# Expert passes written out, gathered columns scaled on ScalarE, and attention matmuls ordered by head pairs

### What does this kernel compute?

```python
def _even_mixer(h, positions, w_in, pool_w, pool_scale, w_out):
    proj = h @ w_in
    q, k, v, u = jnp.split(proj, [A_WIDTH, 2 * A_WIDTH, 3 * A_WIDTH], axis=-1)
    ...
    o_a = _dilated_mixture(q, k, v)          # softmax(q k^T / 8 + mask) v, per head
    o_b = _multiscale_pool(u, pool_w, pool_scale)
    return jnp.concatenate([o_a, o_b], axis=-1) @ w_out

def _swiglu(h, w_gate, w_up, w_down):
    return (jax.nn.silu(h @ w_gate) * (h @ w_up)) @ w_down

def _moe(h, router_w, w_gate, w_up, w_down):
    ...
    for e in range(N_EXPERTS):
        out = out + combine[:, e:e + 1] * _swiglu(t, w_gate[e], w_up[e], w_down[e])
```

### Which lines change?

The compiled loops over experts (on the loads' queue, TensorE, ScalarE and VectorE) become Python loops, so the passes are written out and every wait has a constant. ScalarE scales and shifts both groups of gathered columns; VectorE only makes the low part. In attention TensorE goes by pairs of heads: the scores of two heads, whose operands lie on the upper and the lower 64 rows, are issued alternately, as are the value matmuls, which write the upper and the lower 64 partitions of one bank. The scores of the next pair are issued after the transposes of the pair before.

```diff
--- before.py
+++ after.py
@@ -20,6 +20,7 @@
 FFN = 3584
 NB = FFN // N
 HEADS = 8
+PAIRS = HEADS // 2
 HD = 64
 ROT = 8
 POOLG = 4
@@ -684,7 +685,7 @@
                     sp.dma_start(target(m, kind), src).then_inc(slot_loaded[slot(m)], 16)
 
             expert_tiles(0, 0, None)
-            with sp.Fori(1, NE) as i:
+            for i in range(1, NE):
                 expert_tiles(i, i, i - 1)
             sp.wait_ge(table_ready, 1)
             n_extra = sp.value_load(tabi[0:1, 0:1], min_val=0, max_val=EXTRA_MAX)
@@ -849,39 +850,46 @@
                 wait_free(pe, name)
                 signal_filled(pe.matmul(bank(name)[:, 0:TOK], poolw[:, g, :], pooled[:, g % 2, :], start=True, stop=True), name)
 
-            def scores(h):
-                lo = HD * (h % 2)
-                q, k = qkT[lo:lo + HD, h // 2, :], qkT[lo:lo + HD, 4 + h // 2, :]
-                name = ("score", h)
-                wait_free(pe, name)
-                pe.matmul(bank(name)[:, 0:P], q[:, 0:P], k[:, 0:P], start=True, stop=True)
-                signal_filled(pe.matmul(bank(name)[:, P:3 * P], q[:, P:TOK], k[:, 0:TOK], start=True, stop=True), name)
+            def score_pair(pair):
+                qk = []
+                for h in (2 * pair, 2 * pair + 1):
+                    lo = HD * (h % 2)
+                    wait_free(pe, ("score", h))
+                    qk.append((qkT[lo:lo + HD, h // 2, :], qkT[lo:lo + HD, 4 + h // 2, :]))
+                for i, (q, k) in enumerate(qk):
+                    pe.matmul(bank(("score", 2 * pair + i))[:, 0:P], q[:, 0:P], k[:, 0:P], start=True, stop=True)
+                for i, (q, k) in enumerate(qk):
+                    name = ("score", 2 * pair + i)
+                    signal_filled(pe.matmul(bank(name)[:, P:3 * P], q[:, P:TOK], k[:, 0:TOK], start=True, stop=True), name)
 
             def weigh_values(pair):
 
                 name = ("pv", pair)
                 wait_free(pe, name)
-                for h in (2 * pair, 2 * pair + 1):
+                heads = (2 * pair, 2 * pair + 1)
+                for h in heads:
                     wait_emptied(pe, ("pt", h))
-                    lo = HD * (h % 2)
-                    v = [proj[:, t, 2 * N + h * HD:2 * N + (h + 1) * HD] for t in range(NT)]
-                    pe.matmul(bank(name)[lo:lo + HD, 0:TOK], v[0], pT[:, h % 4, 0:TOK], start=True, stop=False)
-                    mm = pe.matmul(bank(name)[lo:lo + HD, P:TOK], v[1], pT[:, h % 4, TOK:3 * P], start=False, stop=True)
+                v = [[proj[:, t, 2 * N + h * HD:2 * N + (h + 1) * HD] for t in range(NT)] for h in heads]
+                for i, h in enumerate(heads):
+                    pe.matmul(bank(name)[HD * i:HD * i + HD, 0:TOK], v[i][0], pT[:, h % 4, 0:TOK], start=True, stop=False)
+                for i, h in enumerate(heads):
+                    mm = pe.matmul(bank(name)[HD * i:HD * i + HD, P:TOK], v[i][1], pT[:, h % 4, TOK:3 * P], start=False, stop=True)
                 signal_filled(mm, name)
 
-            scores(0)
-            for h in range(HEADS + 2):
-                if h + 1 < HEADS:
-                    scores(h + 1)
-                if h % 2 == 0 and h // 2 < POOLG:
-                    pool_windows(h // 2)
-                if h % 2 == 1 and h // 2 < POOLG:
-                    mix_pooled(h // 2)
-                if 1 <= h <= HEADS:
-                    pe.wait_ge(normed, h)
-                    transposes(("pt", h - 1), [prob[:, (h - 1) % 2, i * P:(i + 1) * P] for i in range(3)])
-                if h >= 2 and h % 2 == 1:
-                    weigh_values((h - 2) // 2)
+            score_pair(0)
+            for pair in range(PAIRS + 1):
+                if pair < POOLG:
+                    pool_windows(pair)
+                if pair:
+                    for h in (2 * pair - 2, 2 * pair - 1):
+                        pe.wait_ge(normed, h + 1)
+                        transposes(("pt", h), [prob[:, h % 2, i * P:(i + 1) * P] for i in range(3)])
+                if pair + 1 < PAIRS:
+                    score_pair(pair + 1)
+                if pair < POOLG:
+                    mix_pooled(pair)
+                if pair:
+                    weigh_values(pair - 1)
             for g in range(POOLG):
                 wait_emptied(pe, ("mix", g))
             for n in range(2):
@@ -1135,7 +1143,7 @@
             gather(1)
             pe.wait_ge(table_ready, 1)
             n_extra = pe.value_load(tabi[0:1, 0:1], min_val=0, max_val=EXTRA_MAX)
-            with pe.Fori(0, NE - 1) as i:
+            for i in range(NE - 1):
                 expert(i)
             expert(NE - 1)
             with pe.If(n_extra > 0):
@@ -1405,13 +1413,12 @@
             def take_gathered(j, it=None):
 
                 name = ("mh", j)
-                if j == 0:
-                    wait_filled(act, name, it)
-                    for cc in range(4):
-                        ins = act.activation(heT[:, cc, :], bank(name, it)[:, cc * P:(cc + 1) * P], ACT.Identity,
-                                             bias=shift[:, 3, cc:cc + 1], scale=gain[:, 3, cc:cc + 1])
-                    signal_emptied(ins, name, it)
-                wait_emptied(act, name, it)
+                wait_filled(act, name, it)
+                for cc in range(4):
+                    c = 4 * j + cc
+                    ins = act.activation(heT[:, c, :], bank(name, it)[:, cc * P:(cc + 1) * P], ACT.Identity,
+                                         bias=shift[:, 3, c:c + 1], scale=gain[:, 3, c:c + 1])
+                hand_over(ins, name, it)
                 act.activation(LH[:, 4 * j:4 * j + 4, 0:P], heT[:, 4 * j:4 * j + 4, :], ACT.Copy).then_inc(lhs_hi, 1)
 
             def expert(it, begun, following):
@@ -1455,7 +1462,7 @@
                 take_gathered(j)
             act.wait_ge(table_ready, 1)
             n_extra = act.value_load(tabi[0:1, 0:1], min_val=0, max_val=EXTRA_MAX)
-            with act.Fori(0, NE - 1) as i:
+            for i in range(NE - 1):
                 expert(i, True, True)
             expert(NE - 1, True, False)
             with act.If(n_extra > 0):
@@ -2074,13 +2081,6 @@
 
             def take_gathered(j, it=None):
 
-                name = ("mh", j)
-                if j == 1:
-                    wait_filled(dve, name, it)
-                    for cc in range(4):
-                        c = 4 + cc
-                        ins = ts(heT[:, c, :], bank(name, it)[:, cc * P:(cc + 1) * P], gain[:, 3, c:c + 1], shift[:, 3, c:c + 1], ALU.mult, ALU.add)
-                    hand_over(ins, name, it)
                 if it is None:
                     dve.wait_ge(lhs_hi, lhs_count(("o", 2), 4) + j + 1)
                 else:
@@ -2155,7 +2155,7 @@
                 take_gathered(j)
             split_until(PARTS, 0)
             n_extra = dve.value_load(tabi[0:1, 0:1], min_val=0, max_val=EXTRA_MAX)
-            with dve.Fori(0, NE - 1) as i:
+            for i in range(NE - 1):
                 expert(i, True, True, i + 1, 0)
             first_extra = dve.value_load(tabi[0:1, 1:2], min_val=0, max_val=NE - 1)
             expert(NE - 1, True, False, first_extra, P)
```

### Where does the old version spend its time?

The page is one execution under the profiler, slowest core; times in us unless marked ns, Lnnn a source line. Parts: engine busy times, 40 slices in busy tenths (PEclk is TensorE's granted clock), DMA queues, the critical chain, the costliest instruction groups (busy, mean ns, idle before and its releaser), DMA issues.

```text
span 1768.3 us, 25833 instructions
## 1 busy us (share of the span) xinstructions
PE 1638.1 (93%) x8466; PEld 1360.8 (77%) x8466; DVE 1443.3 (82%) x1730; ACT 1120.5 (63%) x1321; POOL 102.1 (6%) x117
## 2 busy tenths in 40 slices
PE   8987999997988877699999999999999999999996
PEld 7766788885867676588788788788788788787885
DVE  3878888877573764699899899899898898998896
ACT  1554444444533422488788788788787887887784
POOL 0000000000350630000000000000000000000000
PEclk9988999998988888799999999999999999999998
DMA  9955889885412302199899899899899898998992
GB/s 347 321 191 192 309 310 308 318 301 167 134 57 63 129 2 72 67 362 381 307 363 378 307 369 365 309 376 363 314 370 361 316 375 323 351 372 303 360 368 100
DMA packets 215795, 489.85 MB, mean 277 GB/s; under 512 B 10300, under 2 KB 11816, under 8 KB 215720
## 3 DMA queue, kind: packets, MB, share of 16 engines
q1 hardware_dynamic: 213096, 482.80, 75.8%
q0 software_dynamic: 1152, 4.19, 0.7%
q10 hardware_dynamic: 1472, 1.89, 0.3%
HBM read 487.81 MB, written 1.05 MB: 276 GB/s over the span
## 4 chain that ended last, share of the span: by engine, by line
PE 77%; DVE 11%; ACT 5%; issue 4%; POOL 1%; DMA 0%; DVEq 0%; ACTq 0%; SPq 0%; POOLq 0%
PE bank L705 22%; PE bank L707 22%; PE bank L706 22%; PE bank L756 2%; DVE wl L1680 2%; PE bank L784 1%; ACT wh L1185 1%; DVE acc L1638 1%; PE bank L954 1%; PE bank L962 1%; PE bank L1090 1%; DVE scratch L2137 1%; PE bank L771 1%; POOL scratch L1557 1%; DVE scratch L1931 1%
## 5 line engine op out<-in xcount | busy, mean ns | idle before, releaser
L1185 ACT ACTIVATE wh<-ring 128x1024 fp32r<-128x1024 f32 x820 | 859.2, 1060 | 335.1 <-PE bank L707 324.8
L1680 DVE TENSOR_TENSOR wl<-ring,wh 128x1024 fp32r<-128x1024 f32 x820 | 967.6, 1223 | 123.8 <-ACT wh L1185 93.2
L705 PE MATMUL bank<-wh,LH 128*128 128x512 f32 x1376 | 553.1, 402 | 31.2 <-DVE wl L1680 21.0
L707 PE MATMUL bank<-wh,LL 128*128 128x512 f32 x1376 | 540.9, 393 | 0.0
L706 PE MATMUL bank<-wl,LH 128*128 128x512 f32 x1376 | 540.5, 393 | 0.0
L705 PEld LDWEIGHTS bank<-wh,LH 128*128 128x128 f32 x1376 | 261.7, 190 | 94.9 <-issue 22.8
L707 PEld LDWEIGHTS bank<-wh,LL 128*128 128x128 f32 x1376 | 261.3, 190 | 56.5
L706 PEld LDWEIGHTS bank<-wl,LH 128*128 128x128 f32 x1376 | 262.1, 190 | 52.5 <-issue 1.0
L705 PE MATMUL bank<-wh,actTh 128*128 128x512 f32 x560 | 218.9, 391 | 1.5 <-DVE actTl L1826 1.5
L707 PE MATMUL bank<-wh,actTl 128*128 128x512 f32 x560 | 218.0, 389 | 0.0
L706 PE MATMUL bank<-wl,actTh 128*128 128x512 f32 x560 | 217.9, 389 | 0.0
(11 more groups left out here) (253 smaller groups left out, 1124.3 us busy)
## 6 DMA issues: line engine op xcount, KB each, us to landing
ring<-in_odd_moe_w_gate SPq DMA_DIRECT2D x112, 1024.0 KB, 6.8
ring<-in_odd_moe_w_up SPq DMA_DIRECT2D x112, 1024.0 KB, 6.7
ring<-in_odd_moe_w_down SPq DMA_DIRECT2D x112, 1024.0 KB, 6.5
ring<-in_ada_w SPq DMA_DIRECT2D x48, 1024.0 KB, 6.7
ring<-in_odd_w_in SPq DMA_DIRECT2D x16, 1024.0 KB, 5.3
ring<-in_even_ffn_w_gate SPq DMA_DIRECT2D x14, 1024.0 KB, 6.9
ring<-in_even_ffn_w_up SPq DMA_DIRECT2D x14, 1024.0 KB, 5.5
ring<-in_even_ffn_w_down SPq DMA_DIRECT2D x14, 1024.0 KB, 6.9
```

The lines of the kernel that those rows point to most:

```text
L705: pe.matmul(out, hi, wh[:, w, cols], start=start, stop=False)
L707: return pe.matmul(out, lo, wh[:, w, cols], start=False, stop=stop)
L1185: act.activation(wh[:, g % PARTS, :], w, ACT.Copy).then_inc(hi_ready, 1)
L1680: tt(wl[:, s, :], w, wh[:, s, :].bitcast(F32), ALU.subtract).then_inc(lo_ready, 1)
```

### How long did it take before?

| what | before |
|---|---|
| time, median of 3 runs | 1774.86 us (1773.71 to 1776.38) |
| profiled execution, time and span | 1770.11 us, span 1768.3 us |
| TensorE busy over the span | 1638.1 us (93%) |
| VectorE, ScalarE busy over the span | 1443.3 us (82%), 1120.5 us (63%) |
| 130 us in the expert stage (992 to 1122 us): TensorE, VectorE, ScalarE busy | 128.17, 117.36, 105.62 us |
| granted TensorE clock there | 1.00 of full |
| attention, first score matmul to last value matmul | 107.9 to 133.7 us |
| 31 us around attention (104 to 135 us): TensorE, VectorE, ScalarE busy; granted clock | 24.61, 17.73, 22.46 us; 0.89 |
| table loads of ScalarE ahead of the `wh` copy (L1185) and of Silu (L1428) | 7 and 7, 1283 ns each |

### What was expected?

TensorE was taken to bound the expert stage, with a stall at each of seven boundaries. 10 us less there and 2 us less in attention sum to 12 us: 1774.9 - 12 = 1763 us, range 1756 to 1770.

### Did it help?

New time over old: 0.9908, so faster.

The changed kernel takes 1760.05 us (median, 1756.94 to 1760.92) against 1775.62 us for the kernel before; the ratio is 0.9908, 95% interval 0.9893 to 0.9923. That is 0.9% faster, about 16 us. The profiled executions are 1756.94 us after and 1770.11 us before, spans 1754.9 and 1768.3 us, both at a mean granted clock of 0.959. Each profile shows one execution, and both lie at the quick end: that of the changed kernel is the quickest of its four, and that of the kernel before is quicker than all its four timed executions.

A forecast was written before the change was run, and what follows sets the result against it.

The forecast's parts named there:

- About 1.4 us at each of seven boundaries, 10 us in all: Expert boundaries: VectorE ends the awaited weight half about 1.4 us earlier, leaving about 0.4 us of stall; 10 us less.
- A table load of 1.28 us lies in the chain: Expert boundaries: ScalarE loads a table for 1.28 us before its next weight copy; written out, the load was expected to go.
- VectorE sits idle 0.70 us at the back edge: Expert boundaries: VectorE idles 0.70 us though ScalarE's copy is done, just ahead of the half TensorE needs; the change drops this.
- The scaling moved into ScalarE's idle time: Expert boundaries: 1.36 us of scaling leaves VectorE, and some 1.5 us goes into ScalarE's idle 2.93 us.
- Alternating saves 2 us of attention by overlap: Attention: alternating on row halves overlaps two heads' score matmuls, at most 3 us in all; counted as 2 us less.
- Eight times the instructions to fetch may cost 1 us a pass: Slower case, chance 0.04: instruction fetches beside busy weight loads cost 1 us more per pass; with attention's 2 us, 1785 us.

### Why was the prediction right in direction and range, and which of its steps missed?

**The measured outcome.** The kernel went from 1775.6 to 1760.1 us, ratio 0.9908 (0.9893 to 0.9923). The main cause is that TensorE stands still for less time at the seven boundaries between experts: 3.8 us in all instead of 12.1. VectorE, whose chain there ends in the low part of a weight half, lost a pause of 0.62 to 0.70 us at its loop's back edge and 1.36 us of scaling, and got its input earlier. From the first gather to the last scatter the expert stage fell from 1017.9 to 1003.5 us, 14.4 us, and with attention in its old order it took 1003.6 us. Of the 14.4 us the stalls themselves are 8.3. The rest lies beside them: 1.85 us in the first pass, about 0.4 us in each of the next six, and 1.8 us in the last.

**"About 1.4 us at each of seven boundaries, 10 us in all": right place, too small a sum.** The prediction took a stall of 1.75 us and left 0.4 of it. At the first boundary that is what was measured (1.75 to 0.33 us); at the next five the stall fell by about 1.2 us (1.66 to 1.69 us before, 0.45 to 0.47 us after), and at the last by 0.74 us. So the stalls gave 8.3 us, and the sum left out the rest. In the middle passes, which gained 1.61 to 1.67 us each, a smaller seam one weight half earlier went too: 0.2 us between two matmuls, and 0.1 us at the one behind them. The first pass, which has no boundary before it, gained 1.85 us; with ScalarE's loop alone written out it already gained 1.5 us. Here no additions of VectorE cover the table load, and in the kernel before VectorE waited for the copy behind it:

```profile
743.88 4.70 DVE L1680 TENSOR_TENSOR wl<-ring,wh 128x1024 fp32r<-128x1024 f32 x4 [1.97 <-ACT wh L1185]
```

The last pass gained 2.50 us. There VectorE leaves the loop and reads a register from memory before it goes on, and in the kernel before TensorE stood still longer than elsewhere and then ran 3.4 us at 1.2 GHz. VectorE, TensorE and the windows of the kernel before:

```profile
1630.97 5.77 DVE L1680 TENSOR_TENSOR wl<-ring,wh 128x1024 fp32r<-128x1024 f32 x5 [0.95 <-DVE scratch L2137]
```

```profile
1632.25 0.50 PE L705 MATMUL bank<-wh,LH 128*128 128x512 f32 x1 [1.93 <-DVE wl L1680]
```

```profile
1632.00:1640.00 8.00, 7.75 (x27) 6.24 (x28) 6.54 (x7) 3.53 (x5) 0.00 (x0) 0.79 0.79 311
```

After the change the same stretch (1619 to 1627 us) has a granted clock of 1.00. The extra time of the last pass went with VectorE's loop written out alone (125.72 us) and with the scaling moved alone (125.62 us), but not with ScalarE's loop alone (127.73 us). The traces agree on the clock: where that stall was 1.91 to 1.93 us (the kernel before, ScalarE's loop alone, attention alone) 3.4 us at 1.2 GHz followed and the pass took 127.7 us; in the five others, with a stall of 1.18 to 1.65 us, the clock stayed at 2.4 GHz. That the stall brought the clock down is read from this agreement; no run changed the one without the other.

**"A table load of 1.28 us lies in the chain": wrong at the boundaries.** The load was there, and writing out removed 13 of 14. But with ScalarE's loop alone written out a middle pass fell only from 126.45 to 126.27 us, as VectorE's two additions (1.40 us) stand between the gathered columns and the weight half, and the load ran beside them. It may count for somewhat more once VectorE's loop is written out: with the other three loops written out as well a middle pass fell from 125.72 to 125.37 us, of which the load's share was not isolated. The Trainium skill, "ScalarE: Activation LUTs", section "What ACT_TABLE_LOAD costs", gives 1283 ns for the load and some 1380 ns of drain for a switch. The trace agrees on the first (1283 ns, 14 times) and shows no time for the second: the load at 866.40 us followed the last activation at once, and the next copy began at 867.70 us as the load ended.

**"VectorE sits idle 0.70 us at the back edge": right.** With its loop alone written out the idle time vanished and the pass fell by 0.72 us, though the profile named ScalarE's copy as the releaser. The 0.70 us are those of the first boundary; at the next five VectorE stood idle for 0.62 to 0.63 us, and the additions just ahead got 0.08 us quicker without the loop. In the trace of before the time between the last addition and the next subtraction holds only register instructions, a compare-and-branch, and a gap of 0.31 us (0.25 to 0.26 us at the later ones) behind the branch. The Trainium skill, "Advanced Engine Details and Errata", section "Control Flow Timing", gives about 108 ns for a compare-and-branch; this trace shows 56 to 72 ns for it at the six back edges, and the whole way around cost 0.62 to 0.70 us, so the instruction's own time is the lesser part of it.

**"The scaling moved into ScalarE's idle time": right.** Alone it gave 0.45 us in a middle pass and 5.4 us in all. Writing out all loops alone gave 10.2 us; VectorE's loop by itself gave 6.5 us and ScalarE's 2.4 us, and the 1.3 us that are left were not isolated. Writing out and moving do not simply add, 15.6 against 14.3 us measured together (attention in its old order), since both take from the last pass's extra time: 2.1 us each alone, 2.6 us together.

**"Alternating saves 2 us of attention by overlap": the step that failed.** TensorE's busy time in the stage fell from 22.3 to 18.3 us, but at like clocks the stage took 25.6 us before and 25.9 us after: TensorE then waits longer for ScalarE and VectorE, 9.4 us in all instead of 5.1. The 0.84 us a head that the prediction starts from is what one head alone takes in the trace (122.03 to 122.87 us), though the row it points to does not show it; the first two heads, neighbours already before the change, took 0.87 us together. The overlap was worth nothing, and that the pairs still gave about the 2 us of the sum (with this part alone the ratio was 0.9983, 0.9969 to 0.9997, some 3 us) was luck. It came, as far as the traces tell, through the clock. Attention in the old order was profiled in six executions: one took 25.6 us at a granted clock of 0.87, the others 30.3 to 31.3 us, of which 17.1 to 20.5 us at 1.2 GHz. Both profiled executions with pairs took 26 us at 0.90 and 0.94, but both were among the quickest of their kernel (1756.94 us of a median of 1760.05, and 1769.42 us of 1772.72), so that a typical execution with pairs takes 26 us there is not shown. For it speaks the clock over the whole kernel: a median of 0.9565 in twelve executions with the pairs alone, and of 0.954 in seventeen of the kernel before. The profile of before happened to show the quick case (1770.1 us, median 1774.9), so the prediction could not see this. What in the pair order would keep the clock up was not isolated: TensorE is less busy and idles more often, and no run changed one without the other.

**"Eight times the instructions to fetch may cost 1 us a pass": it did not.** The six written-out passes between the first and the last take 124.65 to 124.83 us, with 70 instead of 42 instruction packets on the queue. Nor was it eight times: the kernel before already held two expert passes in its text, one in the loop and one behind it.

At the first boundary TensorE is still idle for 0.33 us, and this is VectorE's own work, without a pause in it from 864.68 us on. At the last boundary 1.19 us are left, 0.73 us more than at the five before it, and there VectorE pauses for 0.76 us between its additions and the next half:

```profile
1618.86 3.50 DVE L1687 TENSOR_TENSOR wl<-ring,wh 128x1024 fp32r<-128x1024 f32 x3 [0.76 <-ACT wh L1193]
```

The profile names ScalarE's copy, but the copy of that half ended 2.8 us earlier. In the pause VectorE's instruction stream holds the read of a register from memory (`first_extra`, 0.32 us) and three short instructions behind it, and nothing else. The read was not removed in any run.

### What carries over to other kernels?

Find the engine whose chain ends the stall, and price a removal on another engine only by how much earlier it makes that chain: 1.28 us of table load off ScalarE were worth 0.17 us in a middle pass, the back edge of 0.62 to 0.70 us on VectorE was worth 0.72 us. When a hardware loop's body is long and something waits for it right behind the back edge, write that engine's loop out (6.5 us here), take register reads out of that place too where you can (0.76 us of VectorE are left), and look at the first and the last pass by themselves. Where TensorE's clock changes inside a stage, one profile is a draw: compare stage times at like granted clocks, look where the profiled execution lies among the timed ones, and settle the rest by medians.

### What did the runs show of the hardware that was not expected?

- Two heads' scores that stand next to each other in TensorE's queue overlap on the row halves even when not alternated. In the kernel before, whose heads 0 and 1 come one after the other, the eight records of both heads' score matmuls took from 107.87 to 108.74 us, 0.87 us:

```profile
107.87 0.50 PE L857 MATMUL bank<-scratch 64*128 64x128 f32 x4 [1.58 <-ACT scratch L1229]
108.17 0.64 PE L858 MATMUL bank<-scratch 64*128 64x256 f32 x4
108.74 0.70 PE L842 MATMUL bank<-A,scratch 128*128 128x256 f32 x2
```

  A later head between other work (four records) took 0.84 us by itself (122.03 to 122.87 us). So what the pairs bring to TensorE is that the two heads are neighbours in the queue. The value matmuls were neighbours before and took as long as after (125.86 to 126.67 us, and 123.78 to 124.58 us, from the first to the next matmul of another kind).
- A boundary stall may cost more than itself. In the trace of before, TensorE ran at 2.4 GHz (granted clock 1.00), stood idle for 1.93 us at the last boundary, and in the next 8 us was granted 0.79 on average, with 3.4 us at 1.2 GHz from 1633.8 us on. Around the six other boundaries the expert stage of that trace shows 1.00.
- A register read from memory costs VectorE as much as a loop's back edge. At the last boundary of the kernel before, where the loop ends and the read follows, it stood idle for 0.95 us; with its loop written out the read is still there and the idle time is 0.76 us; a back edge took 0.62 to 0.70 us.
